# Scaled products of the late powers on VectorE, diagonals of three chunk-table sets on TensorE

## What was changed

GpSimd no longer makes the scaled products of the powers. VectorE makes those of pair g2 + 1 just ahead of its own work on pair g2. Two of the casts of weights that GpSimd issues move to the loads of blocks 6 and 7. For sets 0 to 2 of the chunk tables ScalarE writes eight diagonal matrices (identity times `d_skip`) behind `prefix_rows`, TensorE adds them by a third matmul into each product, and VectorE's masked product goes straight into `Tm`; set 3 is as before.

```diff
@@ pe_prog, tables(e)
                     pe.matmul(o, xz[0][rows, sl], xz[2][rows, sl], start=True, stop=False)
-                    ins = pe.matmul(o, xz[1][rows, sl], xz[3][rows, sl], start=False, stop=True)
+                    ins = pe.matmul(o, xz[1][rows, sl], xz[3][rows, sl], start=False, stop=e == 3)
+                    if e < 3:
+                        if gh == 0 and gi == 0:
+                            pe.wait_ge(s_di, e + 1)
+                        ins = pe.matmul(o, ident, xz[4 + gh][:, sl], start=False, stop=True)
@@ act_prog
+        def diagonals(e):
+            ac.wait_ge(s_zt, e + 1)
+            for gh in range(2):
+                for gi in range(4):
+                    g = gh * 16 + 4 * e + gi
+                    ins = ac.activation(out=xz[4 + gh][:, gi * 128:(gi + 1) * 128], in_=ident, func=AF.Identity,
+                                        scale=prm[:, P_DD + g:P_DD + g + 1])
+            ins.then_inc(s_di, 1)
@@ act_prog, loop over blocks
             prefix_rows(k - 1)
+            if k - 1 in TABLES_AT:
+                diagonals(TABLES_AT[k - 1])
@@ dve_prog
+        def scaled_powers(g2):
+            v.tensor_tensor(out=TPs[g2 % 2], in0=POW[:, 0, g2, :].unsqueeze(1).broadcast_to([128, 6, 128]),
+                            in1=sm2[:, 12:18, g2:g2 + 1].broadcast_to([128, 6, 128]), op=ALU.mult).then_inc(s_tp, 1)
+
         def later_powers(g2):
+            if g2 == 0:
+                scaled_powers(0)
+            if g2 < 15:
+                scaled_powers(g2 + 1)
             v.wait_ge(s_tp, g2 + 1)
@@ dve_prog, chunk_tables(e)
-                v.tensor_tensor(out=tmpT[gh], in0=ap[:, :].rearrange("p (g x) -> p g x", g=4),
+                dst = Tm[:, gh * 16 + 4 * e:gh * 16 + 4 * e + 4, :] if e < 3 else tmpT[gh]
+                v.tensor_tensor(out=dst, in0=ap[:, :].rearrange("p (g x) -> p g x", g=4),
                                 in1=mask.unsqueeze(1).broadcast_to([128, 4, 128]), op=ALU.mult).then_inc(fr, 1)
             for gh in range(2):
                 freed(v, ("sett", e, gh))
+                if e < 3:
+                    continue
                 for gi in range(4):
@@ pool_prog
-        for k, first, last in ((3, 0, 1), (4, 1, 2), (5, 2, 5), (6, 5, 8), (7, 8, 10)):
+        for k in range(3, 8):
             load_block(k)
-            for g2 in range(first, last):
-                scaled_powers(g2)
+            if k >= 6:
+                cast_weights(1)
...
         for k in (8, 9, 10):
             load_block(k)
-            for g2 in range(*{8: (10, 15), 9: (15, 16), 10: (16, 16)}[k]):
-                scaled_powers(g2)
-            cast_weights(k - 8)
+            cast_weights(2 if k == 10 else 1)
         load_block(11)
-        cast_weights(6)
+        cast_weights(5)
...
-        cast_weights(4)
+        cast_weights(2)
```

More of the change, by code:

```diff
@@ L384, in build @@
     s_zt = sem("tables_zx")
+    s_di = sem("diagonals")
     s_p12 = sem("block_sums")
@@ L2061, in chunk_tables @@
                                                     in1=tmpT[gh][:, gi, :], op0=ALU.mult, op1=ALU.add))
-            need(m)
             if e == 3:
+                need(m)
                 v.memset(tick[:, 1:2], 0.0).then_inc(s_tabs, 1)
@@ L2559, in cmul @@
             tt(oi_, t1, t2, ALU.add)
[L2562 to L2569, removed]
         def pool_edges(t):
```

## The program it belongs to

```python
dt = jnp.exp(log_dt)[:, None]; mag = jnp.exp(lr * dt)
ab_re = mag * jnp.cos(li * dt); ab_im = mag * jnp.sin(li * dt)     # a, one per group and state
bu = einsum('gnh,blgh->blgn', bb, ug)                              # complex input
h[t] = ab * h[t-1] + bu[t]                                         # associative_scan in the reference
y = einsum('ghn,blgn->blgh', c_re, hr) - einsum(..., c_im, hi)
y = y + d_skip * uf
```

## Baseline

| | value |
|---|---|
| time before, median of 3 runs (lowest to highest) | 1295.77 us (1295.3 to 1296.86) |
| profiled execution: time, span of its slowest core | 1290.99 us, 1289.5 us |
| busy in the whole span: PE, DVE, ACT, POOL | 90%, 62%, 45%, 19% |
| 90 to 120 us: PE, DVE, POOL busy; granted clock; DMA share | 19.04, 17.43, 11.09 us; 0.78; 0.59 |
| 120 to 150 us | 30.00, 26.16, 11.95 us; 0.99; 1.01 |
| 150 to 180 us | 20.02, 28.34, 22.97 us; 0.81; 1.01 |
| 180 to 210 us | 26.23, 25.93, 3.16 us; 0.67; 0.99 |

### One profiled run, no edit

How to read it: one execution, slowest core, us unless ns; L and a number is a source line. 1 busy time by engine, 2 the same in 40 slices (tenths; PEclk the granted TensorE clock), 3 DMA queues, 4 the chain that set the end, 5 groups by cost and what they waited for, 6 DMA issues and landing times.

```text
span 1289.5 us, 28935 instructions; the slowest of 8 cores (1279.1 to 1289.5 us)
## 1 busy us (share of the span) xinstructions
PE 1159.6 (90%) x10400; PEld 922.6 (72%) x10400; DVE 793.6 (62%) x1707; ACT 574.6 (45%) x1208; POOL 246.8 (19%) x318
## 2 busy tenths in 40 slices
PE   3787878878899999999999999999999999879996
PEld 1354666656678887878788887788888877758864
DVE  7847888494227878533478697325886843257733
ACT  3795414422355445334553453445655433253332
POOL 1252540443110100014111000140110002500000
PEclk9997978888899999999999999999999999989998
DMA  9975999997236987864368776634687655957912
GB/s 189 170 110 77 134 170 147 164 127 175 64 99 102 147 130 111 200 192 127 102 111 150 120 114 194 213 108 105 105 148 119 115 176 174 175 116 118 160 31 72
DMA packets 36556, 172.81 MB, mean 134 GB/s; under 512 B 8768, under 2 KB 11712, under 8 KB 22848
## 3 DMA queue, kind: packets, MB, share of 16 engines
q0 software_dynamic: 19424, 96.48, 49.3%
q1 hardware_dynamic: 16992, 74.47, 19.2%
HBM read 258.16 MB, written 22.35 MB: 218 GB/s over the span
## 4 chain that ended last, share of the span: by engine, by line
PE 75%; DVE 11%; issue 6%; DMA 4%; ACT 3%; POOL 0%; DVEq 0%; ACTq 0%; SPq 0%; POOLq 0%
PE ps L588 53%; PE ps L1122 3%; DVE s_arena L2263 3%; PE ps L920 2%; PE ps L656 2%; PE ps L634 2%; DMA s_wA<-xpre 2%; PE ps L918 2%; DMA s_arena<-wsrc 1%; PE ps L603 1%; DVE s_wB L1782 1%; PE ps L818 1%; DMA s_wB<-wbf 1%; PE ps L1032 1%; PE ps L684 1%
## 5 line engine op out<-in xcount | busy, mean ns | idle before, releaser
L588 PE MATMUL ps<-s_arena,s_wA 128*128 128x260 bf16 (+1 forms) x6144 | 731.0, 278 | 27.9 <-ACT s_rstd L1292 8.9
L588 PEld LDWEIGHTS ps<-s_arena,s_wA 128*128 128x128 bf16 x6144 | 600.0, 98 | 133.8 <-issue 34.5
L2315 DVE SCALAR_TENSOR_TENSOR s_arena<-s_arena,ps 128x520 f32<-128x520 f32 (+1 forms) x96 | 66.8, 697 | 175.0 <-PE ps L588 82.5
L1460 ACT ACTIVATE s_arena<-ps,s_hbias 128x520 f32<-128x520 f32 (+1 forms) x96 | 66.8, 696 | 161.6 <-PE ps L588 161.6
L2761 POOL DMA_DIRECT2D s_wA<-wplain x68 | 36.4, 535 | 481.7 <-PE ps L588 447.5
L1655 ACT COPY s_arena<-ps 128x264 f32<-128x264 f32 (+3 forms) x154 | 56.1, 412 | 122.7 <-PE ps L588 114.7
L2450 DVE TENSOR_SCALAR s_arena<-s_arena,s_prm 128x520 f32<-128x520 f32 (+1 forms) x88 | 48.5, 552 | 61.5 <-ACT s_ahist L1659 60.8
L2701 POOL TENSOR_TENSOR s_arena<-s_arena 128x520 f32<-128x520 f32 (+1 forms) x32 | 42.7, 1342 | 225.8 <-DVE s_arena L2315 225.8
L2300 DVE SCALAR_TENSOR_TENSOR s_arena<-s_arena,s_prm,s_rstd 128x520 f32<-128x520 f32 (+1 forms) x48 | 35.8, 757 | 75.8 <-ACT s_rstd L1294 75.8
L2458 DVE SCALAR_TENSOR_TENSOR s_arena<-s_arena,s_prm 128x520 f32<-128x520 f32 (+1 forms) x88 | 75.2, 855 | 0.4
L2453 DVE SCALAR_TENSOR_TENSOR s_arena<-s_arena,s_prm 128x520 f32<-128x520 f32 (+1 forms) x88 | 67.2, 764 | 9.2
(11 more groups left out here) (301 smaller groups left out, 1606.2 us busy)
## 6 DMA issues: line engine op xcount, KB each, us to landing
s_wA<-wplain POOLq DMA_DIRECT2D x44, 1024.0 KB, 9.7
s_wA<-wbf SPq DMA_DIRECT2D x40, 1024.0 KB, 6.9
s_wA<-wplain POOLq DMA_DIRECT2D x24, 704.0 KB, 7.6
s_wA<-xpre POOLq DMA_DIRECT2D x12, 1024.0 KB, 14.0
wbf<-wsrc POOLq DMA_DIRECT2D x10, 1024.0 KB, 46.0
s_wB<-wbf SPq DMA_DIRECT2D x20, 512.0 KB, 8.6
s_arena<-xT SPq DMA_DIRECT2D x3, 2080.0 KB, 20.9
yT<-s_arena SPq DMA_DIRECT2D x2, 2080.0 KB, 9.4
```

Source lines behind the costliest of these rows:

```text
L588: ins = pe.matmul(ap[:, hf, 0:hn], lh, rh[:, hf * hn:(hf + 1) * hn], start=kc == 0, stop=kc == kcn - 1)
L1460: ac.activation(out=halves(dst[:, ot % 4, :], t), in_=ap[:, :, 0:t["hn"]], func=AF.Tanh, scale=0.5, bias=hbias[:, br * 8 + ot:br * 8 + ot ...
L2315: v.scalar_tensor_tensor(out=halves(dst, t), in0=halves(gate[:, ot % 4, :], t), scalar=1.0, in1=ap[:, :, 0:hn], op0=ALU.add, op1=ALU.mult) ...
```

## Expected

VectorE was taken to set the pace from 120 to 210 us, with later tiles bound by TensorE. From 1295.8 us, less 12 for the powers, plus 10.5 for the diagonals, came 1294 us; range 1285 to 1302, 8 times in 10.

## Measured

Slower: a run takes 2.2% more time than it did.

The kernel became slower: 1324.05 us median of 4 runs (1313.88 to 1330.01) against 1295.53 us before. The ratio is 1.0224, with a 95% interval of 1.0183 to 1.0265. The profiled execution of after took 1313.88 us, the fastest of its four runs; the span of its slowest core (core 3) was 1312.3 us, against 1289.5 us before. So the traces differ by 22.8 us where the medians differ by 28.5. In the two longest runs (1329.11 and 1330.01 us) the slowest core had a mean granted clock of 0.92, against 0.94 in the profiled one; why is open.

The account below looks back on a forecast made before the run.

Parts of the forecast that it names:

- 12 us gained by the powers on VectorE: Prologue: VectorE no longer waits 13.4 us for GpSimd's products, so the last transposes start about 12 us earlier.
- 10.5 us lost by the diagonals: Chunk tables: the start of the next set moves late by 5 us in set 0, about 3 in set 1, 2.5 in set 2.
- nothing for the casts of weights: Casts that GpSimd issues at block loads: the prediction's sum has no term for moving them.
- six operations: VectorE's work beside each scaled product: GpSimd would no longer slow it.
- a scaled product of 768 columns: On VectorE, in the powers: about 0.9 to 1.0 us each, by 724 ns for 512 columns, ready a pair ahead.
- The stall: TensorE in set 0, ready at 136.99 us, waits some 5 us for ScalarE's eight diagonals, done at about 142.5.
- The third matmul: TensorE's products for the tables: eight extra matmuls cost 8 x 0.21 us, twice that at half clock.
- Set 0 forecast at full clock: TensorE's products in set 0: extra matmuls at 0.21 us each, with half clock prevailing only after 150 us.
- strongest way to a slower kernel: The stall lowers TensorE's clock already in set 0; remaining products and block 9 at half speed, about 8 us more, 1302 us.

## Review

### Why the prediction was wrong

The prediction expected 1294 us: 12 us gained by the powers on VectorE, 10.5 us lost by the diagonals, nothing for the casts of weights. Measured were 1324.05 us against 1295.53 before. The main cause of the slowdown is the diagonals on TensorE, which cost three times what was forecast; the moved casts cost about 10 us more. Put into the kernel before by themselves they made it 1326.8 us, ratio 1.0258 (1.0222 to 1.0293). With all casts in their old places, the kernel took 1314.2 us with the diagonals and 1282.3 us without, a difference of 31.9 us.

- **VectorE's powers, forecast to gain 12 us: right.** With them alone, and the casts of weights issued where they were before, the kernel took 1282.3 us against 1295.0 us, 12.7 us less. With the diagonals in both kernels the powers gained 12.6 us. The parts held too: six operations took 1.66 us once GpSimd was silent, and a scaled product of 768 columns 0.96 us. The forecast for that was 0.9 to 1.0 us from 724 ns for 512 columns, which in proportion gives 1.09; that it hit is partly luck.
- **The casts of weights, in no term of the sum: the missed step.** The change issues one cast at each of the loads of blocks 6 to 8, where there was none. The load of block 9 then took 26.8 us to land, against 11.5 us with the casts moved back, and the median of the loads of blocks 8 to 11 was 29.7 us against 14.2. ScalarE's squares of that block stood ahead of the diagonals in its program, so TensorE's stall in set 0 was 13.18 us and not 5. With the diagonals written ahead of those squares and the casts left as the change has them, that stall was gone on all eight cores and the kernel took 1307.9 us, 16 us less than the change. Moving the casts back gained 9.9 us with the diagonals (1324.05 to 1314.19) and 9.2 us without (1291.53 to 1282.32); the first figure is rough, since the single times of its two kernels overlap.
- **The stall, forecast as 5 us: right for the loads of before,** 5.12 us with the diagonals alone and with the casts moved back. The prediction had read the end of ScalarE's scaling from the trace before, and so took for granted that the load of block 9 would be as early as there.
- **The third matmul, forecast as 0.21 us at full clock and 0.43 us at half: the mis-sized term.** It added 0.62 us at full clock (the products of one table took 1.05 us instead of 0.43) and 1.01 us at half clock (1.87 instead of 0.86, two products of 0.43). The forecast had divided a run of products that all read 64 rows. The new one reads 128, and around it the pace breaks. With a third matmul over 64 rows, at the same clock and behind the same stall, the pace was 0.43 us nearly throughout, and the kernel 12.9 us faster, 1301.3 instead of 1314.2 us.
- **Set 0 forecast at full clock: wrong.** With the casts moved back, behind the stall of 5.12 us the granted clock was 0.50, that is 1.2 GHz, and from the first third matmul to the transposes it took 13.67 us, where all 16 products had taken 3.4 us. The forecast had named this as its strongest way to a slower kernel, with block 9 at half speed too, and priced it at 8 us more, 1302 us. Half of it came true: the products ran at half clock, but block 9 did not: its first 16 matmuls took 3.62 us at a granted clock of 1.00, the same as those of block 8 before. With a third matmul over twice as dear as forecast, in three sets, the price was too low.

By the starts of VectorE's work on each set, with the casts in their old places: from set 0 to set 1 it took 37.3 us with the diagonals and 22.4 without, then 33.1 against 21.8, then 32.5 against 25.8. From set 0 to set 3 that is 32.9 us more, where the forecast had 5 + 3 + 2.5 = 10.5, and the difference of the two kernels is 31.9 us. The measured parts, -12.7 us for the powers, +31.9 for the diagonals and +9.9 for the casts, add up to the whole because each is the step from one kernel to the next, so their sum proves nothing. What does speak for them is that each came out alike from another starting point: the powers 12.6 us with the diagonals in place, the diagonals 30.6 us on the kernel before, the casts 9.2 us without the diagonals.

The Trainium skill, "TensorE: Matmul & The Clock Gate", section "LDWEIGHTS (loading the stationary operand)", says that a weight load takes time by its columns and not by its rows. The trace agrees: the two loads of a 128-row product took 0.50 us together at half clock, and those of a 64-row product 0.50 or 0.54. So no longer load explains the price. What shows instead is a gap ahead of the load where the number of rows changes. TensorE's weight loads (PEld) in the changed kernel, where L690 is the third matmul, and in the kernel before at the same clock, where L690 is the line of the eight transposes behind the products:

```profile
141.45 0.50 PEld L685 LDWEIGHTS ps<-s_wB 64*128 64x128 f32 x2 [0.23 <-issue]
141.83 0.54 PEld L686 LDWEIGHTS ps<-s_wB 64*128 64x128 f32 x2
142.60 0.50 PEld L690 LDWEIGHTS ps<-s_wB,s_cst 128*128 128x128 f32 x2 [0.22 <-issue]
```

```profile
155.86 0.54 PEld L684 LDWEIGHTS ps<-s_wB 64*128 64x128 f32 x2
156.29 0.54 PEld L685 LDWEIGHTS ps<-s_wB 64*128 64x128 f32 x2
156.72 0.54 PEld L684 LDWEIGHTS ps<-s_wB 64*128 64x128 f32 x2
...
161.49 1.57 PEld L690 LDWEIGHTS ps<-s_cst,s_wB 128*128 128x128 f32 x8 [0.22 <-issue]
```

There is a gap of 0.22 or 0.23 us at each step between 64 and 128 rows, in either direction, and none between two loads of 64 rows. The kernel before shows the same gap where its transposes over 128 rows begin, and none among the eight of them, whose loads took 1.57 us in all. In the changed kernel the transposes follow a third matmul over 128 rows, and there no gap stands (that matmul's loads began at 151.96 us and took 0.50 us, the transposes' at 152.34). So it is the step between the two row counts that is dear, as far as transposes can stand for products; no kernel here ran several 128-row products in a row.

For the late load, the Trainium skill, "DMA: Bandwidth & Descriptors", section "Two DMAs through the same engine are not ordered", says that within one queue of a DMA engine descriptors start in order. The trace agrees, as far as landings show it: in the changed kernel the load of block 8, a cast, the load of block 9, a cast and the load of block 10 landed in the order of their issue, at 113.7, 122.9, 129.6, 137.4 and 145.6 us. With the casts moved back, the load of block 9 was issued at 103.1 us and landed 11.5 us later. Both kernels kept the DMA engines busy there (by the profile a share of 1.06 and 0.90), so place in the queue and shared bandwidth were not told apart; that the moved casts delay the loads holds either way.

### What to carry to other kernels

Price an extra matmul by a row of its own shape between its own neighbours: one over 128 rows between pairs over 64 cost 1.01 us at half clock where the mean of its neighbours said 0.43. When work moves to an engine, write out what stands ahead of it in that engine's program and what each of those instructions waits for; here the diagonals stood behind squares that waited for a load. And a diff that takes work off an engine that issues transfers may move the transfers too: read those lines as changes of their own, since three casts issued earlier took back 9 of the 13 us that the powers had gained.

### What the runs showed that was not expected

- Float32 products over 64 rows ran at 0.43 us each at 1.2 GHz (0.21 us at 2.4 GHz); one over 128 rows among them made a group of three take 1.87 us (1.05 us).
- With the casts moved back, TensorE was busy for 24.62 us in 97 to 122 us, at a granted clock of 1.00, just ahead of its wait of 5.12 us, and the products behind the wait ran at 0.50. In the change the clock stood at 0.50 through the 15.2 us of float32 products, of which TensorE was busy for 15.12, at 0.92 in 154.5 to 156.5 us, when the bf16 products of the block sums ran, and at 1.00 behind them.
- The cores gained unevenly from the powers. In the profiled executions the spans ran from 1279.1 to 1289.5 us before, from 1265.0 to 1280.9 with the powers alone, and from 1270.0 to 1291.8 with the powers and the moved casts; what spreads them is open.
